# Four more modulation groups between the heads of attention, and the sample's key rows between the last gate and the second key product

## What was changed

The four modulation groups of the batch between the gates leave the key stage and join the twelve between the heads: `NEARLY` goes from 12 to 8, and the extra `fill` calls are at the steps 7 to 10. Their loads leave their places in front of and among the key weights. The wait of the page gathers, which counts `NEARLY`, now ends after the eighth group. `sample_k` moves from behind the first part of `M2` to between the last gate and `M2`; the third part of `M1` moves before the gate `r` 1; `key_sums` moves behind the third part of `M2`. On VectorE the second scan (`recur(1)`) moves behind the last part of `M2` and the copy of the wide queries.

```diff
--- before.py
+++ after.py
@@ -92,10 +92,10 @@
 HEADS = [("sf"[n % 2], n // 2) for n in range(2 * H)]
 NH = len(HEADS)
 
-NEARLY = 12
+NEARLY = 8
 LATE = len(ADA) - NEARLY
 NB = 4
-BATCHES = [range(n, n + 1) for n in range(NF)] + [range(NF, NEARLY)]
+BATCHES = [range(n, n + 1) for n in range(NF)]
 NQG = 10
 
 V_STEPS = [("M1", 0, 0), ("M1", 1, 1), ("M2", 0, 0), ("M1", 2, 2), ("M2", 1, 1), ("M1", 3, 3), ("M2", 2, 2), ("M2", 3, 3)]
@@ -112,7 +112,7 @@
 V_ACT = V_DONE["M2"]
 FIRST_FILL = 4
 EARLY = 2
-SECOND_FILL = (11, 12)
+SECOND_FILL = (7, 8, 9, 10, 11, 12)
 
 
 def v_cols(u):
@@ -367,15 +367,11 @@
                     ada_load(2 * q + 3)
             for n in range(NW):
                 load(n)
-            ada_load(NF)
-            ada_load(NF + 1)
             load(UNIT_AT["k", 0])
-            ada_load(NF + 2)
             sp.dma_start(gate_w[:], i["gate_w"]).then_inc(gate_full, 16)
             sp.dma_start(con[:], i["con"]).then_inc(con_full, 16)
             for g in range(1, 4):
                 load(UNIT_AT["k", g])
-            ada_load(NF + 3)
             for n in range(UNIT_AT["v", 0], UNIT_AT["up", 0]):
                 load(n)
 
@@ -721,7 +717,6 @@
             decay_rows(1)
             input_rows(1)
             root_rows(0)
-            take_mod(len(BATCHES) - 1)
             root_rows(1)
             take_keys("M2", 0)
             recur(0)
@@ -733,11 +728,11 @@
             take_keys("M2", 1)
             dve.wait_ge(ks_mm, 1)
             v.tensor_scalar(keys[HD:P, :, HK - 1], ps[HD:P, 7, 448:448 + 2 * H], 1.0 / 32, None, ALU.mult).then_inc(ks_out, 1)
-            recur(1)
-            dve.sem_inc(lru_done, 1)
             take_keys("M2", 2)
             dve.wait_ge(qb_mm, 1)
             v.tensor_copy(q_bc[:], ps[:, 6:8, 0:W]).then_inc(qb_out, 1)
+            recur(1)
+            dve.sem_inc(lru_done, 1)
             dve.wait_ge(*unit_full("k", 3))
             add("kT4", k21, k21, k11, ALU.subtract)
             dve.wait_ge(ks_out, 1)
@@ -1078,9 +1073,8 @@
             gate_rows("r", 0)
             keep_keys("M1", 1)
             gate_rows("i", 0)
-            ada_copy(len(BATCHES) - 1)
+            keep_keys("M1", 2)
             gate_rows("r", 1)
-            keep_keys("M1", 2)
             gate_rows("i", 1)
             decays(0)
             decays(1)
@@ -1387,21 +1381,16 @@
 
             k_product("M1", 0)
             gates("r", 0)
-            ada(NF)
-            ada(NF + 1)
             k_product("M1", 1)
             gates("i", 0)
-            ada(NF + 2)
-            ada(NF + 3)
+            k_product("M1", 2)
             gates("r", 1)
-            k_product("M1", 2)
             gates("i", 1)
-            ada_turn(len(BATCHES) - 1)
+            sample_k()
             k_product("M2", 0)
-            sample_k()
             k_product("M2", 1)
+            k_product("M2", 2)
             key_sums()
-            k_product("M2", 2)
             queries_wide()
             for product in K_ORDER[2:]:
                 for f in range(WT):
```

## The computation

```python
mod = jax.nn.silu(c) @ w_ada + b_ada
sh1, sc1, g1, sh2, sc2, g2 = [m[:, None, :] for m in jnp.split(mod, 6, axis=-1)]
h = x * (1 + sc1) + sh1
fq, fk, fv, fg, sq, sk, sv, xr, xg = jnp.split(h @ w_in, IN_SPLITS, axis=-1)
...
fox = fox_attention(...)             # 6 heads
sb = stick_breaking_attention(...)   # 6 heads
lru, h_last, lru_conv_new = recurrent_branch(xr, xg, ...)   # gates r and i, then a scan
mix = jnp.concatenate([fox, sb, lru], axis=-1) @ w_out
x = layer_norm(DN_ALPHA * x + g1 * mix, ln1_g, ln1_b)
h2 = x * (1 + sc2) + sh2
...                                  # gated ConvFFN
x = layer_norm(DN_ALPHA * x + g2 * ffn, ln2_g, ln2_b)
```

## The kernel as it stood

| what | before |
|---|---|
| median time (lowest to highest) | 491.8 us (491.51 to 492.15) |
| the profiled execution's own time | 496.33 us |
| its span, slowest core (all cores) | 494.5 us (485.2 to 494.5 us) |
| TensorE matmul busy | 455.0 us (92%), mean granted clock 0.990 |
| VectorE, ScalarE, GpSimd busy | 239.3, 134.5, 22.5 us |
| DMA | 88.99 MB, mean 180 GB/s |

### Its profile

One profiled execution on the slowest core, in us unless ns is written; L12 is line 12 of the kernel. 1 busy time (PEld: TensorE's weight loads), 2 busy tenths in 40 slices (PEclk: granted clock), 3 DMA queues, 4 the chain that ended last, 5 costly groups with the idle time before them and its releaser, 6 DMA issues.

```text
span 494.5 us, 7759 instructions; the slowest of 8 cores (485.2 to 494.5 us)
## 1 busy us (share of the span) xinstructions
PE 455.0 (92%) x3209; PEld 333.6 (67%) x3209; DVE 239.3 (48%) x561; ACT 134.5 (27%) x327; POOL 22.5 (5%) x15
## 2 busy tenths in 40 slices
PE   2598899879999999999997899999999999999993
PEld 1355586434444445655565777776989999999993
DVE  1111179549998131534325788784379223222235
ACT  1122275273010212100142655553042111111123
POOL 1000000100381000000000000000000000000000
PEclk9999999998999999999998999999999999999998
DMA  7999999360023730022019555540558888888821
GB/s 184 277 272 305 319 324 315 136 254 0 1 70 103 276 96 0 2 85 85 1 30 304 210 167 174 165 159 23 190 194 297 276 307 282 302 292 298 290 91 43
DMA packets 14290, 88.99 MB, mean 180 GB/s; under 512 B 1776, under 2 KB 2432, under 8 KB 5424
## 3 DMA queue, kind: packets, MB, share of 16 engines
q1 hardware_dynamic: 13392, 81.34, 50.2%
q0 software_dynamic: 864, 7.17, 4.0%
HBM read 87.12 MB, written 1.38 MB: 179 GB/s over the span
## 4 chain that ended last, share of the span: by engine, by line
PE 77%; DMA 14%; DVE 4%; ACT 2%; SPq 2%; issue 1%; DVEq 0%
PE ps L1677 16%; PE ps L1519 15%; PE ps L1365 13%; PE ps L1689 8%; DMA ada_ring<-in_w_ada 8%; DMA area_h<-in_x 3%; PE ps L1653 3%; DMA gate_w<-in_gate_w 3%; PE ps L1545 3%; PE ps L1596 2%; PE ps L1570 2%; PE ps L1478 2%; PE ps L1549 2%; PE ps L1283 1%; PE ps L1335 1%
## 5 line engine op out<-in xcount | busy, mean ns | idle before, releaser
L1677 PE MATMUL ps<-area_k,ring 128*128 128x131 f32 (+1 forms) x640 | 73.4, 275 | 0.0
L1677 PEld LDWEIGHTS ps<-area_k,ring 128*128 128x128 f32 x640 | 72.6, 191 | 0.0
L1365 PE MATMUL ps<-area_h,ring 128*128 128x512 f32 x96 | 43.0, 597 | 1.0 <-ACT area_p L1059 1.0
L1689 PE MATMUL ps<-area_h,ring 128*128 128x129 f32 x352 | 40.9, 275 | 0.0
L958 DVE TENSOR_SCALAR area_p<-area_v,vec 128x131 f32<-128x131 f32 x22 | 6.4, 289 | 70.6 <-ACT area_v L1226 70.5
L1283 PE MATMUL ps<-area_h,area_k 128*128 128x342 f32 x96 | 33.8, 497 | 7.2 <-DVE area_h L499 7.2
L1689 PEld LDWEIGHTS ps<-area_h,ring 128*128 128x128 f32 x352 | 40.1, 192 | 0.0
L1365 PEld LDWEIGHTS ps<-area_h,ring 128*128 128x128 f32 x96 | 17.7, 189 | 23.0 <-issue 22.7
L1519 PE MATMUL ps<-ring,area_h 128*128 128x390 f32 x96 | 32.9, 494 | 0.0
L1283 PEld LDWEIGHTS ps<-area_h,area_k 128*128 128x128 f32 x96 | 18.7, 206 | 19.5 <-issue 13.6
L1224 ACT ACTIVATE area_v<-ps,vec 128x2 f32<-128x2 f32 x20 | 5.2, 262 | 87.6 <-PE ps L1677 87.6
(11 more groups left out here) (303 smaller groups left out, 703.8 us busy)
## 6 DMA issues: line engine op xcount, KB each, us to landing
ring<-in_w_up SPq DMA_DIRECT2D x22, 1024.0 KB, 5.8
ada_ring<-in_w_ada SPq DMA_DIRECT2D x12, 1024.0 KB, 14.8
area_h<-in_w_ada SPq DMA_DIRECT2D x12, 1024.0 KB, 5.6
ring<-in_w_down SPq DMA_DIRECT2D x11, 1024.0 KB, 5.5
area_h<-in_x SPq DMA_DIRECT2D x8, 513.0 KB, 16.3
ring<-in_w_out SPq DMA_DIRECT2D x4, 1024.0 KB, 5.9
ring<-in_w_q SPq DMA_DIRECT2D x3, 1024.0 KB, 23.1
ring<-in_w_k SPq DMA_DIRECT2D x4, 768.0 KB, 13.5
```

The lines of the kernel that those rows point to most:

```text
L1365: last = mm(ps[:, b + f, 0:HK - 1], weights[:, k, f * P:f * P + P], tokens[:, k, 0:HK - 1], start=k == 0 and product in ("M1", "M2", "M7") ...
L1677: last = mm(ps[:, 3 + p % 4, at:at + n], w[:, k, j * P:j * P + P], (hc if p < EARLY else h2)[:, k, first:first + n], start=k == 0, stop=k ...
L1689: last = mm(ps[:, m // 3, m % 3 * NY:m % 3 * NY + NY], w[:, k, m * P:m * P + P], gated[:, p], start=p == 0 and m % 3 == 0, stop=p == FT - ...
```

## Measured

Run time went up by 6.6%.

| what | before | after, first measurement | after, repeated | after, repeated again |
|---|---|---|---|---|
| median time, us | 491.98 | 526.1 | 499.48 (before beside it 493.36) | 498.98 (before beside it 493.56) |
| ratio to before, 95% interval | 1 | 1.0662 [1.0631, 1.0694] | 1.0114 [1.0076, 1.0152] | 1.0107 [1.0051, 1.0163] |

The change makes the kernel slower. In every execution of the first measurement four to six of the eight cores had a mean granted TensorE clock of 0.81 to 0.93, while the kernel before took 491.51 to 492.52 us in its four executions beside it; later the kernel before met such a low clock too, so the change's own price is read from the two repeats (+1.1%), whose ratios leave out the executions with a low clock.

A forecast was written before the change was run, and what follows sets the result against it. The prediction took TensorE to bound the kernel where the change acts, nearly without a break from the queries to the heads. Its terms, -4 + 4.3 + 3 = +3.3 us, gave 495.0 us, range 490.6 to 498.4 us.

The forecast's parts named there:

- front part: From gates and keys to the wide queries: last gate 3.3 us earlier, products behind the queries about 4 us earlier, -4 us.
- four groups at full price between the heads: Between the heads, where TensorE has hardly a gap: four modulation groups return at 1.07 us each, +4.3 us.
- early gathers against the weights: Page gathers start at about 55, not 97 us, 3.15 MB; query weights come up to 5 us later, taken as +3 us.
- The bound: Ahead of the wide queries: VectorE needs 19 us from the last gate's eviction to the keys' sums; the queries wait.
- waits of 0.95 and 2.62 us: Behind the last gate (0.95 us) and ahead of the sample's rows (2.62 us): TensorE waits the new order can fill.
- The other side: Query weights keep their slack, half the groups between heads hide under ScalarE waits: 490.0 us; faster by over 0.2%: chance 0.2.

## Looking back

### Why the prediction was wrong

The prediction was 495.0 us, 3.3 us above the kernel before, with a range of 490.6 to 498.4 us: a front part won back (-4 us), four groups at full price between the heads (+4.3 us), early gathers against the weights (+3 us). The direction was right; the size missed, in the first measurement by far.

**The main cause of the measured 526.1 us is the clock, and the step that failed is that the sum had no term for it.** It took every matmul at the length that it has at full clock, as the kernel before showed it, without a reason why that should hold. In the profiled execution cores 0, 1, 6 and 7 ran from 126 to 290 us at 0.80 to 0.81 of the TensorE clock, with TensorE busy for 98% of that stretch, and ended at 518.9 to 522.0 us; the other four ran the same program there at 0.98 to 1.00 and ended at 489.5 to 493.6 us. From the first wide query to the output product the four slow cores took 252.8 to 255.3 us, the others 224.7 to 225.1 us: 28 to 30 of the 34 us.

What brings this clock on stays open. I first blamed the new idle of 5.64 us ahead of the wide queries, where the clock falls to 0.50 (1.2 GHz) on all cores. That idle is neither enough nor needed. With it added to the kernel before, three of four executions had no such cores and the kernel took 500.19 us (1.0105 [1.0032, 1.0179]); the changed kernel with only the gathers held kept the idle and took 494.95 us (1.0017 [0.9975, 1.0059]), with a low clock in 2 of 10 executions; and with the idle filled by spare matmuls cores still fell to a low clock in 2 of 10. Repeated twice unedited, the changed kernel took 499.48 and 498.98 us, and low clocks showed in 2 of its 13 executions and in 8 of 22 of the kernel before beside it. So the low clock isn't shown to come from the change; why it met all executions of the changed kernel in the first measurement, and none of the four of the kernel before beside it, isn't shown.

The Trainium skill, page "TensorE: Matmul & The Clock Gate", section "Seeing it yourself", tells of a current limiter that takes a whole die to 13/16 of the clock. The level agrees, as 13/16 is 0.81, but not the extent: in the profiled execution cores 0 and 1 had 0.81 while cores 2 and 3 of the same die had 1.00; a whole die near that level stands in single executions only (cores 0 to 3 at a mean of 0.81 to 0.82 in one of 571.91 us).

**The change's own price is about 5.5 us (1.0114 and 1.0107), not 3.3: the term of the gathers was too small.** The forecast took +3 us, up to 5, for the query weights that come later. Until the gathers moved, the query matmuls took 14.1 to 14.3 us from first to last start on every core. In the profile of the repeat that took 499.48 us they took 14.2 to 23.0 us, +3.4 us in the mean over the cores and +8.8 us on the worst; in that of the other repeat 17.0 to 22.4 us, +5.3 us in the mean and +8.2 us on the worst. The time is that of the slowest core, and both the length of the queries and their start decide which core that is: in the first of these profiles core 5, with 19.9 us from 64.9 us on, ended at 499.4 us, and core 7, with 23.0 us from 60.7 us on, at 498.5 us. With the gathers held until the sample's key rows were done, the queries were back at 14.2 us on all cores, and the kernel stood at 1.0017 of before: holding them takes back nearly the whole loss. The mechanism was named rightly: the gathers of 3.15 MB landed 14.9 and 21.3 us after their issue among the weights (core 7 of the first of these profiles), against 7.7 and 11.6 us when held to a stretch without loads. The Trainium skill, page "DMA: Bandwidth & Descriptors", section "Queues, rings and completion order", says that each DMA engine takes turns among the queues that have work for it, packet by packet. The trace agrees as far as it shows: both queues move data in one stretch, and the weights of the queries come later.

**The front part was right, a little small, and the new order had no part in it.** Forecast: the products behind the wide queries start 4 us earlier. Measured, from the last query matmul to the first of the wide queries: 42.9 to 45.4 us before, 39.3 to 39.4 us after on every core, so about 5 us. The bound was also named: on core 0 VectorE needs 19.0 us from the last gate's eviction to the sums of the keys, as forecast, and what TensorE gains ahead of that point turns into an idle of 5.64 us. But the forecast let the new order fill waits of 0.95 and 2.62 us. With the four groups moved and the order left as before, the same distance was 39.3 to 39.4 us as well, with the idle in pieces of 1.30, 1.30 and 3.70 us: the groups' leaving gave the whole gain.

**The groups between the heads were right, but the restart was left out.** Forecast +4.3 us. From the first wide query to the output product the kernel before took 218.1 to 220.9 us, the changed kernel 223.8 to 225.1 us in the repeat, about +5 in the mean. With the idle filled by six spare matmuls that stretch took 221.3 to 224.2 us, 2.0 us less in the mean, with the wide queries at 1.57 in place of 2.90 us. The kernel before with the idle added took 220.5 to 223.7 us, 2.1 us more in the mean than without. So by both some 2 us of the +5 are the restart at the lower clock, and the groups themselves cost about 3 us, less than their 4.3 us of matmuls.

So in executions without the low clock the forecast came within about 2 us of the price partly by luck: the restart that it left out and the groups that it took a little too dear largely cancel.

**The other side.** The forecast's strongest way to a faster kernel, 490.0 us, needed the query weights untouched and half of the groups hidden. Neither came: weights were waited for on seven of eight cores of the repeat, and most of the groups' price was paid.

### What to carry to other kernels

Work that is taken from the bounding engine is won only as far as the next wait for another engine lets it: here 4.6 us of modulation matmuls left the stage, and a wait of 5.64 us for VectorE stood where they had been useful filling; put back between the heads they cost about 3 us. A new order that moves waits ahead of such a point only joins them: waits of 1.30, 1.30 and 3.70 us became two of 1.30 and 5.64 us, and the point came no earlier. When a wait that counts finished work is changed, look at what else it releases: here a count going from 12 to 8 let 3.15 MB of gathers loose among the weights, and taking that alone back brought the kernel from 1.0114 to 1.0017 of before. Price a contention term for the slowest core and not for the mean, and measure a surprise of 7% a second time, both kernels and with the clock of every core, before explaining it by the change.

### What the runs showed of the hardware that I had not expected

In the profiled execution of 523.81 us cores went down to 0.81 of the clock in pairs (0 and 1, 6 and 7), while the neighbours on the same die ran the same instructions at 1.00; the long key products took 699 ns a record at 0.81 (core 0) and 592 ns at 1.00 (core 5), in the mean. It lasted about 165 us, until the heads began, and it cost 28 to 30 us on those cores. Every one of the kernels met low clocks in some executions, the kernel before in 11 of 41 over the three later measurements, in a few of them on a whole die.

After an idle of 5.6 us TensorE restarted at 0.50 and twelve small matmuls took 2.90 us in place of 1.57 us; in the kernel with spare matmuls in that place the clock stayed at 1.00 from 113 to 125 us.

With two queues in use the delay of the query matmuls, which wait for the weights, differed widely between cores that run the same program: 0 to 8.8 us in one execution, 2.8 to 8.2 us in another.
